# First norm of a tile moved from the scan into the SSD output products of the tile in front; x2 rows kept on chip until the tile is finished

**Profile.** How to read it: one execution, slowest core, us unless ns; L and a number is a source line. 1 busy time by engine, 2 the same in 40 slices (tenths; PEclk the granted TensorE clock), 3 DMA queues, 4 the chain that set the end, 5 groups by cost and what they waited for, 6 DMA issues and landing times.

```text
span 3057.9 us, 58969 instructions; the slowest of 8 cores (3046.7 to 3057.9 us)
## 1 busy us (share of the span) xinstructions
PE 2754.4 (90%) x17500; PEld 1419.2 (46%) x17810; DVE 1778.6 (58%) x3836; ACT 1487.5 (49%) x4060; POOL 1157.7 (38%) x1570
## 2 busy tenths in 40 slices
PE   3967779999999999999999999999999999998977
PEld 2434434555445544455445544455445544454433
DVE  4645628674387537775387536775387636764231
ACT  2545516654266534665266534665266534664231
POOL 1036631354504562155503562154503562154501
PEclk9976689999999999999999999999999999999989
DMA  9987485796553355433553345433553354343534
GB/s 194 229 158 150 111 200 179 175 213 174 195 187 132 130 185 186 151 121 125 194 185 132 132 163 202 146 132 117 197 190 132 132 165 180 119 155 135 186 135 142
DMA packets 83285, 494.23 MB, mean 162 GB/s; under 512 B 10256, under 2 KB 10768, under 8 KB 34960
## 3 DMA queue, kind: packets, MB, share of 16 engines
q1 hardware_dynamic: 75312, 435.32, 41.7%
q0 software_dynamic: 7664, 55.12, 11.4%
HBM read 466.59 MB, written 79.45 MB: 179 GB/s over the span
## 4 chain that ended last, share of the span: by engine, by line
PE 60%; DVE 12%; DMA 11%; issue 10%; ACT 5%; POOL 1%; SPq 0%; DVEq 0%; ACTq 0%; POOLq 0%
PE psf L498 36%; PE psf L737 13%; DMA yp<-s_xb 2%; DMA wb_xbc<-s_wsl 2%; DMA s_wsl<-wb_gat 2%; DMA s_wsl<-w_xbc 2%; PE psf L790 1%; DVE s_HD L1468 1%; PE psf L788 1%; DMA s_wsl<-w_ada 1%; PE psf L649 1%; DVE s_VT L1264 1%; DMA s_wsl<-wb_so 1%; DVE s_xn L1248 1%; DVE s_bc L1479 1%
## 5 line engine op out<-in xcount | busy, mean ns | idle before, releaser
L498 PE MATMUL psf<-s_uT,s_wsl 128*128 128x512 bf16 x3493 | 798.8, 385 | 78.9 <-DVE s_bc L1481 28.1
L498 PEld LDWEIGHTS psf<-s_uT,s_wsl 128*128 128x128 bf16 x3584 | 349.2, 99 | 507.5 <-issue 117.4
L498 PE MATMUL psf<-s_VT,s_wsl 128*128 128x512 bf16 x1964 | 466.1, 380 | 7.2 <-DVE s_VT L1264 2.8
L737 PE MATMUL psf<-s_wsl,s_HD 128*128 128x512 bf16 x1977 | 468.4, 380 | 3.9 <-issue 0.9
L1185 ACT ACTIVATE s_E<-psf,s_da 128x128 f32<-128x128 f32 x1024 | 291.9, 368 | 228.4 <-PE psf L790 225.7
L1851 POOL TENSOR_TENSOR s_xg<-s_xs_all,s_wts 128x256 bf16<-128x256 bf16 x256 | 162.3, 634 | 611.5 <-DVE s_wts L1624 611.1
L1873 POOL TENSOR_TENSOR s_zs_all<-s_ybf,s_zs_all 128x256 bf16<-128x256 bf16 x256 | 176.8, 691 | 504.3 <-DVE s_ybf L1657 504.1
L1638 DVE TENSOR_TENSOR s_Mg<-s_E,psf 128x512 bf16<-128x512 f32 (+1 forms) x264 | 176.5, 668 | 253.0 <-ACT s_E L1185 251.2
L498 PEld LDWEIGHTS psf<-s_VT,s_wsl 128*128 128x128 bf16 x2048 | 194.3, 98 | 201.3 <-issue 7.5
L737 PEld LDWEIGHTS psf<-s_wsl,s_HD 128*128 128x128 bf16 x2048 | 196.1, 98 | 196.1 <-issue 2.4
L1017 ACT ACTIVATE s_HD<-psf,s_colp 128x512 f32<-128x512 f32 x256 | 195.5, 783 | 182.8 <-PE psf L498 137.3
(11 more groups left out here) (277 smaller groups left out, 4309.4 us busy)
## 6 DMA issues: line engine op xcount, KB each, us to landing
s_wsl<-wb_xbc SPq DMA_DIRECT2D x56, 1024.0 KB, 5.6
s_wsl<-wb_up SPq DMA_DIRECT2D x56, 1024.0 KB, 4.8
s_wsl<-wb_dn SPq DMA_DIRECT2D x56, 1024.0 KB, 4.9
s_xb<-xp SPq DMA_DIRECT2D x64, 512.0 KB, 4.5
s_wsl<-wb_z SPq DMA_DIRECT2D x28, 1024.0 KB, 5.5
s_wsl<-wb_gat SPq DMA_DIRECT2D x28, 1024.0 KB, 6.2
s_wsl<-wb_so SPq DMA_DIRECT2D x28, 1024.0 KB, 7.7
x_scr<-s_xb SPq DMA_DIRECT2D x32, 512.0 KB, 6.9
```

The lines of the kernel that those rows point to most:

```text
L498: inst = e.matmul(out, lhsT=l, rhs=r, start=(i == 0), stop=(i == n - 1))
L737: inst = e.matmul(bank[j][0:nt, 0:512], lhsT=HD_[:, fc, o:o + nt], rhs=state["W"][:, kk, :], start=(fc == 0), stop=(fc == 31))
```

**Timings so far.**

| what | value |
|---|---|
| median of the timed runs | 3063.8 us (3063.34 to 3066.0) |
| the profiled execution's own time | 3058.95 us |
| its span, slowest core (core 4) | 3057.9 us |
| TensorE busy | 2754.4 us (90%) |
| VectorE / ScalarE / GpSimd busy | 58% / 49% / 38% |
| granted TensorE clock, mean, all cores | 0.960 to 0.964 |
| DMA moved | 494.23 MB |
| x2 of the first and of the last tile begins | 457.9 and 2906.2 us |

**Task.**

```python
# per layer (DEPTH = 1, D_MODEL = 1024, D_FF = 4096, D_INNER = 2048)
u = rms_norm(x, g_pre_mix) * (1 + sc1) + sh1            # the "first norm"
z, xbc, dt_raw, p, gates = split(u @ w_in)
xs, bm, cm = split(silu(causal_dwconv(conv_hist, xbc)))
y, h_final = ssd_chunked(xs, softplus(dt_raw + dt_bias), a, bm, cm, h0)   # the "scan"
y = y + xs * d_skip
y_ssd = (group_rms_norm(y * silu(z)) * g_ssd_norm) @ w_ssd_out            # SSD output products ("so")
y_pool = grouped(multiscale_pool(p), w_pool_group) * pool_scale           # ("pl")
mix = (sig(g_ssd) * y_ssd + sig(g_pool) * y_pool) @ w_o
x2 = x + gt1 * rms_norm(mix, g_post_mix)
v = rms_norm(x2, g_pre_mlp) * (1 + sc2) + sh2           # the "second norm"
out = x2 + gt2 * rms_norm(square(relu(v @ w_up)) @ w_down, g_post_mlp)
```

**Patch.** The first norm of `t1` (ScalarE statistics, VectorE scaling, TensorE transposes, VectorE eviction) is done in `gates_and_output(t)`: the statistics after the gate evictions, the scalings after the mixes of output columns 0 to 3, the transposes after pool products 1, 2, 4 and 5, the evictions after mixes 2, 3, 5 and 6. It was done for `t2` in the scan. The x rows "r", once they are x2, stay in their buffers until y is made in place and stored; the store of x2, its scratch tensor and its read back ("f") are gone. The order of the buffers and of the queue follows: x of `t1` ("n"), then x of `t` ("r"). Cut out of the diff are signatures that only gain an argument.

```diff
@@ -154,7 +154,6 @@
     poolp_d = dout("poolp", [128, 8, 15])
     pools_d = dout("pools", [128, 8, 15])
     gs_scr = dscr("gs_scr", [2, 128, D], F32)
-    x2_scr = dscr("x2_scr", [NP_TOK, D], F32)
 
     ident_b = sb([128, 128], BF16, "ident_b")
     ones_f = sb([128, 128], F32, "ones_f")
...
@@ -310,9 +309,6 @@
         r = t.row0 + t.offs[j]
         return yp_d[r:r + t.subs[j], :]
 
-    def x2_rows(t, j):
-        return x2_scr[t.row0 + t.offs[j]:t.row0 + t.offs[j] + t.subs[j], :]
-
     def steps():
 
         for it in range(-1, NT):
...
@@ -394,13 +390,12 @@
         return pre, [(rest[cut[2 * i]:cut[2 * i + 1]], rest[cut[2 * i + 1]:cut[2 * i + 2]]) for i in range(K)]
 
 
-    xseq = [("n", tiles[T], j) for T in range(min(2, NT)) for j in range(len(tiles[T].subs))]
+    xseq = [("n", tiles[0], j) for j in range(len(tiles[0].subs))]
     for t, t1, t2 in steps():
         if t is not None:
+            if t1 is not None:
+                xseq += [("n", t1, j) for j in range(len(t1.subs))]
             xseq += [("r", t, j) for j in range(len(t.subs))]
-            if t2 is not None:
-                xseq += [("n", t2, j) for j in range(len(t2.subs))]
-            xseq += [("f", t, j) for j in range(len(t.subs))]
     xidx = {(k_, t_.ti, j_): n for n, (k_, t_, j_) in enumerate(xseq)}
 
     def xb(kind, t, j):
...
@@ -432,15 +427,13 @@
 
         return s_t if n == 3 else s_sq
 
-    def n1_at(t, t2, i, phase):
-
-        m = i - (21 if t is None else 0)
-        return m // 3 if t2 is not None and m >= 0 and m % 3 == phase and m // 3 < len(t2.subs) else None
-
     def head_at(t, i):
 
         return HEAD[(i - 2) // 3] if t is None and i >= 2 and (i - 2) % 3 == 0 and (i - 2) // 3 < len(HEAD) else None
 
+    N1T_AT = {1: 0, 2: 1, 4: 2, 5: 3}
+    N1_SCALE_AT = {0: 0, 1: 1, 2: 2, 3: 3}
+    N1_EVICT_AT = {2: 0, 3: 1, 5: 2, 6: 3}
     n_gat0 = fresh[("gat", 0)]
     n_so = fresh[("so", 0)]
     n_mlp = fresh[("up", 0)]
...
@@ -599,6 +592,8 @@
                     b = bank_for(("pl", T, dc), ("mB", T, dc))
                     product(b[:, 0:TT], [(wpool[:, gi * 2 + kc, (dc % 2) * 128:(dc % 2 + 1) * 128], pmT[gi * 2 + kc][:, 0:TT])
                                          for kc in range(2)]).then_inc(S["pl"], mark("pl", T, dc))
+                    if t1 is not None and dc in N1T_AT:
+                        norm_transposes(t1, N1T_AT[dc], "n1t", "xn1")
                 if s:
                     pe.wait_ge(S["yge"], at("yge", "S", 0, 1))
                     s_features(("s_so", cb), (), W, 16, 2, s_ygv, sb_so, 2 * cb)
...
@@ -830,9 +825,6 @@
                     y_transposes(q, j, half, bank_at(3 if t is None else 7, ("ygt", q.ti, j, half), ("yge", q.ti, j, half)))
                 for u in slots[i][0]:
                     unit(t, u)
-                nj_ = n1_at(t, t2, i, 2)
-                if nj_ is not None:
-                    norm_transposes(t2, nj_, "n1t", "xn1")
                 if i >= 1:
                     outputs(i - 1)
                 blk = head_at(t, i)
...
@@ -977,6 +969,8 @@
                 for gb in (2, 3):
                     gate_evict(t, gb)
                     s_gate_evict(gb)
+            for j in range(len(t1.subs)) if t1 is not None else ():
+                norm_stats(t1, j, 1)
             for j, nt in enumerate(t.subs):
                 act.wait_ge(S["ssa"], had("ssa", T - 1, tiles[T - 1].lj))
                 for ob in range(2):
...
@@ -1193,9 +1187,6 @@
                 if i <= K:
                     for u in slots[i][0]:
                         unit(t, u)
-                    nj_ = n1_at(t, t2, i, 1)
-                    if nj_ is not None:
-                        norm_stats(t2, nj_, 1)
                     for u in slots[i][1]:
                         unit(t, u)
             if t is not None:
...
@@ -1438,6 +1429,11 @@
                 dve.wait_ge(S["ge"], at("ge", T, 8 + dc))
                 e.scalar_tensor_tensor(out=Er[1][:, 0:TT], in0=bank[bk("pl", T, dc)][:, 0:TT], scalar=colp[:, C_PSC + dc:C_PSC + dc + 1],
                                        in1=gT[8 + dc][:, 0:TT], op0=ALU.mult, op1=ALU.mult).then_inc(S["mB"], mark("mB", T, dc))
+                if t1 is not None:
+                    if dc in N1_EVICT_AT:
+                        norm1_evict(t1, N1_EVICT_AT[dc])
+                    if dc in N1_SCALE_AT:
+                        norm_scale(t1, N1_SCALE_AT[dc], "xn1")
             for j, nt in enumerate(t.subs):
                 dve.wait_ge(S["sq"], at("sq", "o", T, j, 1))
                 dve.wait_ge(S["lnr"], had("lnr", "o", T - 1, tiles[T - 1].lj))
...
@@ -1689,15 +1685,6 @@
                 if i <= K:
                     for u in slots[i][0]:
                         unit(t, u)
-                    nj_ = n1_at(t, t2, i, 1)
-                    if nj_ is not None:
-                        norm_scale(t2, nj_, "xn1")
-                    nj_ = n1_at(t, t2, i, 2)
-                    if nj_ is not None:
-                        if t is None:
-                            for p in range(2):
-                                dve.wait_ge(S[f"gst{p}"], 32)
-                        norm1_evict(t2, nj_)
                     for u in slots[i][1]:
                         unit(t, u)
             if t is not None:
...
@@ -1824,9 +1811,10 @@
 
         def finish_rows(t, j):
             T, nt = t.ti, t.subs[j]
-            row = xb("f", t, j)
+            row = xb("r", t, j)
             pool.wait_ge(S["fm0"], at("fm0", T, j))
-            x_loaded(pool, "f", t, j)
+            pool.wait_ge(S["x2"], at("x2", T, j))
+            pool.wait_ge(S["xn2"], at("xn2", T, j))
             e.tensor_tensor(out=row[0:nt, 0:512], in0=row[0:nt, 0:512], in1=dn0[j][0:nt, :], op=ALU.add)
             e.tensor_tensor(out=row[0:nt, 512:1024], in0=row[0:nt, 512:1024], in1=ftail[j][0:nt, :], op=ALU.add).then_inc(
                 S["fin"], mark("fin", T, j))
...
@@ -1934,11 +1922,10 @@
             if n in stored or kind == "n":
                 return
             slot, nt = n % NX, t.subs[j]
-            sp.wait_ge(S["x2" if kind == "r" else "fin"], at("x2" if kind == "r" else "fin", t.ti, j))
+            sp.wait_ge(S["fin"], at("fin", t.ti, j))
             n_st[slot] += 1
             stored[n] = 16 * n_st[slot]
-            dst = x2_rows(t, j) if kind == "r" else y_rows(t, j)
-            e.dma_start(out=dst, in_=xbuf[slot][0:nt, :]).then_inc(S[f"xst{slot}"], 16)
+            e.dma_start(out=y_rows(t, j), in_=xbuf[slot][0:nt, :]).then_inc(S[f"xst{slot}"], 16)
 
         def x_upto(kind, t, j):
 
...
@@ -1957,16 +1944,7 @@
                     else:
                         store(n - NX)
                         sp.wait_ge(S[f"xst{n % NX}"], stored[n - NX])
-                        if pk == "r":
-                            sp.wait_ge(S["xn2"], at("xn2", pt_.ti, pj))
-                if kd == "f":
-                    m = xidx[("r", tt.ti, jj)]
-                    store(m)
-                    sp.wait_ge(S[f"xst{m % NX}"], stored[m])
-                    src = x2_rows(tt, jj)
-                else:
-                    src = x_rows(tt, jj)
-                e.dma_start(out=xbuf[n % NX][0:nt, :], in_=src).then_inc(S[f"xl{n % NX}"], 16)
+                e.dma_start(out=xbuf[n % NX][0:nt, :], in_=x_rows(tt, jj)).then_inc(S[f"xl{n % NX}"], 16)
 
         def gate_row_in(r):
 
...
@@ -1989,23 +1967,31 @@
         for t, t1, t2 in steps():
             if t is not None:
                 w_next(4)
-                x_upto("r", t, 0)
                 sp.wait_ge(S["y"], at("y", t.ti, t.lk))
                 sp.wait_ge(S["wpc"], 16)
                 e.dma_start(out=wpool.rearrange("p a b -> p (a b)"), in_=wb_pool).then_inc(S["wp"], 16)
                 if t.ti:
                     w_next(1)
-                x_upto("r", t, 1)
+                x_upto("n", t1, 0)
+                x_upto("n", t1, 1)
                 sp.wait_ge(S["st"], at("st", t.ti, t.lk))
                 for i in range(2):
                     sp.wait_ge(S[f"gst{i}"], 32)
                 e.dma_start(out=G1, in_=gs_scr[0]).then_inc(S["lG1"], 16)
                 if t.ti:
                     w_next(1)
+                x_upto("n", t1, 2)
+                x_upto("n", t1, 3)
+                w_next(4)
+                x_upto("r", t, 1)
+                if t.ti:
+                    w_next(1)
                 x_upto("r", t, 2)
-                w_next(2)
+                if t.ti:
+                    w_next(1)
                 x_upto("r", t, 3)
-                w_next(4)
+                if t.ti == 0:
+                    w_next(2)
                 if t.ti == 0:
                     sp.wait_ge(S["s_ph"], at("s_ph"))
                     e.dma_start(out=pools_d, in_=phS[:]).then_inc(S["sph1"], 16)
...
@@ -2016,18 +2002,12 @@
                 w_next(3)
                 e.dma_start(out=histS[:], in_=convT_d).then_inc(S["s_lhs"], 16)
                 e.dma_start(out=phS[:], in_=poolT_d).then_inc(S["s_lps"], 16)
-                w_next(3)
```

(35 more changed lines are left out.)

**Predicted.** TensorE was taken to set the pace, waiting in the gate products only for weight blocks on one in-order DMA queue. 3064 - 26 + 66 = 3104 us, with shorter stores 3094 us; range 3050 to 3125.

**Effect.** The kernel now needs 2.1% more time.

The changed kernel takes 3130.05 us (median; the kernel before beside it on the same chip 3066.0 us). The ratio of the two is 1.0214, with a 95% interval of 1.0202 to 1.0227: slower by about 66 us by this ratio. The medians in this document are over all executions, and the ratios leave out those in which one die ran at a lower clock than the other and several per cent longer. The forecast of slower held; the time lies 5 us above the range.

A forecast was written before the change was run, and what follows sets the result against it.

The forecast's parts named there:

- The forecast of slower: Whole kernel: predicted 3094 us, with chances 0.75 slower, 0.07 within 0.2% and 0.18 faster.
- the sum: Whole kernel: 3064 us less 26 gained in scans plus 66 lost to the queue, 3104; with shorter stores 3094 us.
- Time at the lower clock behind a stall: Behind the wait for the first SSD block: perhaps 1 us of lower clock per tile, in six tiles.
- The idle time of TensorE that would come back in the scans: First half of steady scans: 3 us of the 5.2 us idle comes back, six times.
- shorter stores: Store waits in the gate products: an allowance that took the forecast from 3104 to 3094 us.
- all four waits for stores: Between gate block 2 and the first SSD block: 8, 5, 9 and 5 us, so TensorE stands about 10 us more.
- the two old waits: Kernel before, after gate block 2: the queue waits for y stores, read as 7.9 and 9.1 us.
- TensorE waits only for weight blocks: Gate products: TensorE sets the pace and waits only for weight blocks on the one in-order DMA queue.
- the forecast 66: Six tiles with old y and new x: 11 us each, about 10 of stall and perhaps 1 of lower clock.
- The 5.2 us of idle time: First half of a steady scan: TensorE busy 79.82 of 85 us; at most part of the idle 5.2 us returns.
- the first scan gives 8 us: First scan, without MLP products to fill it: TensorE stood 7.2 us for scaled rows; gain taken as 8 us.
- the dropped x2 traffic: Scan: not writing and reading x2 gains nothing, since no weight block is late there.

**Why the direction was right and the size was not.**

The main cause: the order of the one DMA queue. For the first norm to stand in the SSD output products, the x rows of the next tile must be on chip by then, and each load needs the y rows of the tile in front to have left the buffer. In the changed kernel four such waits (6.8, 5.3, 10.3 and 5.8 us in one tile) stand between gate block 2 and the first SSD weight block; the kernel before had two. With the norm in its new place, but the stores issued ahead and the waits for them put behind the next weight blocks, the kernel took 3059.4 us where the change takes 3130 us, ratio 0.9969 (0.9955 to 0.9982) to the kernel before; with the old norm place and the new queue order it took 3153.5 us, ratio 1.0267 (1.0247 to 1.0287). Taken away the loss goes, put in alone it comes.

That mechanism was forecast, and it held. What failed are terms of the sum. Time at the lower clock behind a stall was put at 1 us per tile and cost 3.7 us. The idle time of TensorE that would come back in the scans was put at 3 us per tile and was 1.6 us. The ring in which PSUM banks are handed out was left out and cost 10.1 us. And 10 us were taken off for shorter stores, which did not come.

Point by point:

- Forecast: all four waits for stores stand ahead of the first SSD block, which is issued about 10 us later, and TensorE stands as much. Right in mechanism: estimated 8, 5, 9 and 5 us, measured 6.8, 5.3, 10.3 and 5.8 us, and the SSD block left 31.2 us after gate block 2 where it was 18.8 us. TensorE waited 51.3 us longer in the gate products of six tiles, 8.6 us per tile. (Of the two old waits that the estimate went by, the second was 8.7 us; the 9.1 us ran on to the next weight block.)
- Forecast: in the gate products TensorE waits only for weight blocks. Not quite: in the kernel before 8.2 of its 23.4 us of idle time there, in six tiles, had other causes, evictions by VectorE above all. With the change they are 8.5 us, so the loss is not in them.
- Forecast: perhaps 1 us per tile of lower clock behind the stall. This term was mis-sized. Around most of the stalls the granted clock drops to the lower of its two levels, 1.2 in place of 2.4 GHz. Core 4 of the changed kernel, TensorE's timeline at the start of one tile's SSD products (start, duration, instructions, idle before):

```profile
1845.05 5.30 PE L491 MATMUL psf<-s_xs_all,s_wsl 128*128 128x512 bf16 x16 [2.80 <-DMA s_wsl<-wb_so]
...
1850.61 3.62 PE L491 MATMUL psf<-s_xs_all,s_wsl 128*128 128x512 bf16 x16
...
1854.50 0.61 PE L499 MATMUL psf<-s_ident_b,s_xn 128*128 128x128 bf16 x8
1854.94 3.62 PE L491 MATMUL psf<-s_xs_all,s_wsl 128*128 128x512 bf16 x16
```

  The same 16 matmuls take 5.30 us behind 2.80 us of idleness and 3.62 us later. Over tiles 1 to 6 the time that TensorE was busy at the lower level rose by 24.5 us in the gate products and by 19.0 us in the SSD products. At half the clock half of that is lost: 22 us, or 3.7 us per tile, where 1 us was allowed. The stages agree: the gate products grew by 64.1 us, 12.8 us more than the waiting, and the SSD products by 9.5 us more than the transposes that moved there. The Trainium skill, page "TensorE: Matmul & The Clock Gate", Part 1, says that the gate passes half of the clock pulses after idleness and all of them once the engine has been busy. The trace agrees: it has these two levels and no other, and the lower one comes during or soon after 91 of the 105 waits of over 1.5 us that the eight cores have between the start of the gate products and the first SSD product. The waiting came out shorter than forecast (51 us for 60 us) and the clock dearer (22 us for 6 us), so both together are 64.1 + 9.5 = 73.6 us for the forecast 66.
- Forecast: the matmuls only move, the transposes fit between the products of their new place, and of TensorE's idle time in the scan 3 us per tile come back, 18 us in all. The move is right, the size is not. The scans became 20.4 us shorter, but only 9.6 us of that was idle time (37.8 us before, 28.2 us after), 1.6 us per tile. The rest is the time of the 32 transposes of a tile, which went along: eight of them put off the next products by 0.44 us (1854.50 to 1854.94 above), four times a tile, 10.5 us in six tiles. Net gain 10 us. The 5.2 us of idle time that stood in the first half of a scan were an upper bound, and over half of them was taken for granted without a row that shows what the norm's part in them is.
- Forecast: the first scan gives 8 us. It did: up to the SSD products of tile 0 the stretch from the first scan on became 7.9 us shorter, and the wait for scaled rows in the first scan (7.2 us) is gone. The second scan, that of tile 1, gave 5.1 us; the whole start gave 15.4 us, of which 3.8 us, before the first scan, do not come back in the other runs with the norm in its new place and so are not put down to the change.
- Not foreseen: the projection stages grew by 10.1 us. PSUM banks are handed out in a ring, and four more uses in the gates-and-output stage turned it by four places, so that the first MLP products had to wait 2.1 us for banks whose token transposes ScalarE had yet to evict. With nothing but four more places of the ring passed over, the stages went back to 611.1 us from 620.0 us (609.9 us before), and this wait is gone. Of the 10.1 us, 6.2 us is idle time of TensorE; the time at the lower clock rose as well, by 8.5 us.
- Not foreseen: in the last tile the queue waits stand between the SSD blocks and the W_o blocks, so the gate stage is 2.4 us shorter and what follows is 5.6 us longer.
- Forecast: the dropped x2 traffic is worth nothing. Right in the steady tiles: with x2 written out and read back again the scans took 884.0 us and without it 883.8 us.
- Forecast: the sum is 3104 us, allowing for shorter stores 3094 us. The allowance rested on no row, and the stores weren't shorter: the four waits took 28.2 us where 27 us had been estimated. The sum without it was still 26 us short: 8 us of stall and clock, 8 us of scan gain, 10 us of projections and 3 us of the last tile, against 7 us more gained at the start, make 22 us. The other 4 us: the kernel before took 3066 us beside the changed one, and the sum began at 3064 us; and the timed medians differ by 64 us where the mean spans of the profiled executions differ by 62 us.

Added up from the stages: 73.6 (stall with its clock) + 10.5 (transposes in the SSD stage) - 20.4 (scans) - 15.4 (start) + 10.1 (projections) + 3.3 (last tile) = 61.7 us, the difference of the mean spans.

Why the landing of a store takes so long when it leaves behind a weight block: in the kernel before, a store with nothing ahead of it let the next load go after 2.7 us, and one behind a gate block after 7.9 us. These are its lines; the load at 1815.54 us ends the second of the two old waits:

```profile
1788.74 0.34 SPq L1941 DMA_DIRECT2D yp<-s_xb  x1
1791.42 0.33 SPq L1969 DMA_DIRECT2D s_xb<-xp  x1
...
1797.17 0.32 SPq L1929 DMA_DIRECT2D s_wsl<-wb_gat  x1
1797.58 0.39 SPq L1941 DMA_DIRECT2D yp<-s_xb  x1
1805.45 0.33 SPq L1969 DMA_DIRECT2D s_xb<-xp  x1
...
1815.54 0.33 SPq L1969 DMA_DIRECT2D s_xb<-xp  x1
```

The Trainium skill, page "DMA: Bandwidth & Descriptors", section "Queues, rings and completion order", says that on each DMA engine the descriptors of one queue are taken in ring order, so a store stands behind a block issued before it; the measured 2.7 and 7.9 us agree. No run took this apart from other traffic on the DMA engines.

**What to carry to other kernels.**

A load that needs a buffer emptied by a store puts the whole landing time of that store into an in-order queue; issue the store where its data is ready, put weight blocks that are due soon behind it, and wait only then. When work moves between stages, follow what its inputs ask of the queue, and price a stall of TensorE with the slow-clock time behind it, here 22 us on 51 us of waiting. Moved instructions also turn shared rings of buffers, so look at who gets which bank after them.

**What the runs showed that was not expected.**

The stalls of a few microseconds cost about 40% more than their length: in tiles 1 to 6 the lower clock level covered 64.4 us of the gate and SSD products with the change, 2.6 us before, and 3.4 us once the stores were issued early. And 33 MB of DRAM traffic taken off a queue that had room left gate stages and scans unchanged to within 0.3 us in six tiles.
